# Stick-breaking attention on one core: three sets of head buffers, and scores and softplus made two heads ahead

### Which function is being tuned?

```python
def stick_breaking_attention(q, k, v):          # 12 heads of 64, S = 256
    # A[t,s] = sigmoid(z_ts) * prod_{s<j<t} (1 - sigmoid(z_tj)), s < t ; o_t = sum_s A[t,s] v_s
    for blk in range(S // SB_BLOCK):            # blocks of 128 queries
        z = jnp.einsum('bhtd,bhsd->bhts', qb, kb) * scale
        mask = s_pos[None, :] < t_pos[:, None]
        neg_log_1m_beta = jnp.where(mask, jax.nn.softplus(z), 0.0)
        rest = lax.cumsum(neg_log_1m_beta, axis=3, reverse=True) - neg_log_1m_beta
        log_a = jax.nn.log_sigmoid(z) - rest
        a = jnp.where(mask, jnp.exp(log_a), 0.0)
        outs.append(jnp.einsum('bhts,bhsd->bhtd', a, vb))
```

### Which lines change?

A third set of head buffers is laid into `HID`, a buffer of the experts' code. Scores and softplus of head 1 are made before the loop, and in iteration h those of head h + 2 instead of h + 1; the waits that protect the buffers follow (three heads back instead of two). The PSUM banks of the scores stay two. GpSimd clears a third AM array.

```diff
--- before.py
+++ after.py
@@ -319,6 +319,7 @@
         QB, KB, VB = ar(0, 6, S), ar(1536, 6, S), ar(3072, NT, MIX)
         QM1 = ar(4608, 2, S)
         SBW = [[ar(5120 + 1536 * z + 384 * k, 384) for k in range(4)] for z in range(2)]
+        SBW.append([HID[:, 384 * k:384 * k + 384] for k in range(4)])
         PN1, PT1 = ar(8192, 4, NT, S), [ar(10240 + 512 * h, 2, S) for h in range(4)]
 
         GB = ar(0, 4, S)
@@ -891,17 +892,18 @@
             yclaim(0)
             yclaim(1)
             z_head(0)
+            z_head(1)
             la = Y[:, 1, 512:1024]
             for h in range(HEADS_B):
                 if h + 3 < 10:
                     unit1(h + 3)
-                if h + 1 < HEADS_B:
-                    z_head(h + 1)
+                if h + 2 < HEADS_B:
+                    z_head(h + 2)
 
                 if h:
                     pe.wait_ge(s["log_a"], h)
                 pe.wait_ge(s["sp_ready"], h + 1)
-                SP = SBW[h % 2][1]
+                SP = SBW[h % 3][1]
                 diag, sp_diag = (v[:, 0:384].rearrange("p (a b) -> p a b", b=P)[:, 0:3:2, :] for v in (la, SP))
                 pe.matmul(diag, NSUF[:, :], sp_diag, start=True, stop=True)
                 pe.matmul(la[:, P:S], NSUF[:, :], SP[:, P:S], start=True, stop=False)
@@ -912,7 +914,7 @@
                         have(3 * (hh // 4) + 2)
                     r, c = slice(64 * (hh % 2), 64 * (hh % 2) + 64), hh // 2
                     o = Y[r, c // 4, (c % 4) * S:(c % 4 + 1) * S]
-                    AM = SBW[hh % 2][3]
+                    AM = SBW[hh % 3][3]
                     w = slice(hh * 64, (hh + 1) * 64)
                     pe.matmul(o[:, 0:P], VB[:, 0, w], AM[:, 0:P], start=True, stop=True)
                     pe.matmul(o[:, P:S], VB[:, 0, w], AM[:, P:S], start=True, stop=False)
@@ -1487,25 +1489,26 @@
 
 
             def soft(h):
-                A = SBW[h % 2][0]
+                A = SBW[h % 3][0]
                 act.wait_ge(s["z_full"], h + 1)
-                if h >= 2:
-                    act.wait_ge(s["sp_ready"], h - 1)
+                if h >= 3:
+                    act.wait_ge(s["sp_ready"], h - 2)
                 after(act.activation(A, PB[:, 2 + h % 2, 0:384], ACT.Abs))
                 after(act.activation(A, A, ACT.Exp, scale=-1.0))
                 act.activation(A, A, ACT.Ln, bias=COLS[:, 0:1]).then_inc(s["sp_act"], 1)
 
             table(LOG_EXP_SET)
             soft(0)
+            soft(1)
             for h in range(HEADS_B):
                 if h + 3 < 10:
                     unit1(h + 3)
-                if h + 1 < HEADS_B:
-                    soft(h + 1)
+                if h + 2 < HEADS_B:
+                    soft(h + 2)
                 act.wait_ge(s["log_a"], h + 1)
-                EA, AM = SBW[h % 2][2:4]
-                if h >= 2:
-                    act.wait_ge(s["so_full"], h - 1)
+                EA, AM = SBW[h % 3][2:4]
+                if h >= 3:
+                    act.wait_ge(s["so_full"], h - 2)
                 did(act.activation(AM[:, P:S], EA[:, P:S], ACT.Exp))
                 ea = EA.rearrange("p (a b) -> p a b", b=P)[:, 0:3:2, :]
                 act.activation(ea, ea, ACT.Exp).then_inc(s["ea_done"], 1)
@@ -2246,9 +2249,9 @@
 
             def soft(h):
 
-                A, SP, LS = SBW[h % 2][0:3]
-                if h >= 2:
-                    dve.wait_ge(s["am_ready"], h - 1)
+                A, SP, LS = SBW[h % 3][0:3]
+                if h >= 3:
+                    dve.wait_ge(s["am_ready"], h - 2)
                 dve.wait_ge(s["sp_act"], h + 1)
                 did(dve.scalar_tensor_tensor(out=LS, in0=PB[:, 2 + h % 2, 0:384], scalar=0.0, in1=A, op0=ALU.min, op1=ALU.subtract))
                 after(dve.scalar_tensor_tensor(out=SP, in0=PB[:, 2 + h % 2, 0:384], scalar=0.0, in1=A, op0=ALU.max, op1=ALU.add))
@@ -2581,9 +2585,9 @@
             gates(0)
             norm(0, 21 + 4)
             pool.wait_ge(s["w_used"], 21 + 48)
-            for z in range(2):
+            for z in range(3):
                 ins = pool.memset(SBW[z][3], 0.0)
-                if z:
+                if z == 2:
                     ins.then_inc(s["am_zero"], 1)
                 else:
                     after(ins)
```

### What did one profiled run look like?

How to read it: one execution, slowest core, us unless ns; L and a number is a source line. 1 busy time by engine, 2 the same in 40 slices (tenths; PEclk the granted TensorE clock), 3 DMA queues, 4 the chain that set the end, 5 groups by cost and what they waited for, 6 DMA issues and landing times.

```text
span 1740.0 us, 28897 instructions
## 1 busy us (share of the span) xinstructions
PE 1684.6 (97%) x11787; PEld 1548.7 (89%) x11787; DVE 1065.8 (61%) x1365; ACT 886.6 (51%) x1221; POOL 82.7 (5%) x127
## 2 busy tenths in 40 slices
PE   8999999999999999999999999999999999999998
PEld 8988899879878998789998978999899998989997
DVE  7766587877556778774545556544555456655554
ACT  6455447756545467553445655443534445353443
POOL 8000020003000200000000000000000000000000
PEclk9999999999999999999999999999999999999999
DMA  8540858956207689655554335555465555555552
GB/s 262 157 145 25 278 194 289 340 194 194 73 1 237 231 276 334 217 171 175 191 191 131 126 105 169 192 187 176 143 195 192 185 181 163 173 170 180 182 193 73
DMA packets 236782, 317.24 MB, mean 182 GB/s; under 512 B 5593, under 2 KB 210736, under 8 KB 236688
## 3 DMA queue, kind: packets, MB, share of 16 engines
q1 hardware_dynamic: 234112, 309.09, 54.0%
q0 software_dynamic: 2576, 6.83, 1.4%
HBM read 314.84 MB, written 1.06 MB: 182 GB/s over the span
## 4 chain that ended last, share of the span: by engine, by line
PE 88%; DVE 7%; ACT 3%; issue 1%; DMA 1%; SPq 0%; DVEq 0%; ACTq 0%
PE PB L389 18%; PE PB L391 17%; PE PB L390 17%; PE Y L389 7%; PE Y L390 7%; PE Y L391 7%; PE PB L581 2%; PE PB L582 2%; PE PB L583 2%; DVE LO L1694 1%; PE Y L795 1%; ACT HI L1122 1%; PE PB L680 1%; DVE ST L1771 1%; PE Y L624 1%
## 5 line engine op out<-in xcount | busy, mean ns | idle before, releaser
L1694 DVE TENSOR_TENSOR LO<-RAW,HI 128x1024 fp32r<-128x1024 f32 (+2 forms) x488 | 570.7, 1214 | 268.9 <-ACT HI L1122 267.7
L389 PE MATMUL PB<-XTH,HI 128*128 128x256 f32 x2128 | 606.4, 285 | 11.1 <-DVE XTL L1743 7.3
L390 PE MATMUL PB<-XTL,HI 128*128 128x256 f32 x2128 | 603.4, 284 | 0.0
L391 PE MATMUL PB<-XTH,LO 128*128 128x256 f32 x2128 | 603.4, 284 | 0.0
L1122 ACT ACTIVATE HI<-RAW 128x1024 fp32r<-128x1024 f32 (+2 forms) x488 | 478.8, 1034 | 211.6 <-PE PB L391 174.2
L389 PEld LDWEIGHTS PB<-XTH,HI 128*128 128x128 f32 x2128 | 409.6, 193 | 17.3 <-DVE XTL L1743 8.3
L390 PEld LDWEIGHTS PB<-XTL,HI 128*128 128x128 f32 x2128 | 409.7, 193 | 1.6
L391 PEld LDWEIGHTS PB<-XTH,LO 128*128 128x128 f32 x2128 | 409.6, 192 | 0.0
L389 PE MATMUL Y<-HI,HH 128*128 128x512 f32 x384 | 150.2, 391 | 1.1 <-DVE HL L1714 1.1
L390 PE MATMUL Y<-LO,HH 128*128 128x512 f32 x384 | 150.0, 391 | 0.0
L391 PE MATMUL Y<-HI,HL 128*128 128x512 f32 x384 | 149.4, 389 | 0.0
(11 more groups left out here) (433 smaller groups left out, 2408.5 us busy)
## 6 DMA issues: line engine op xcount, KB each, us to landing
RAW<-in_ffn_pre_w_gate SPq DMA_DIRECT2D x22, 1024.0 KB, 5.3
RAW<-in_ffn_pre_w_up SPq DMA_DIRECT2D x22, 1024.0 KB, 5.4
RAW<-in_ffn_pre_w_down SPq DMA_DIRECT2D x22, 1024.0 KB, 4.8
RAW<-in_ffn_post_w_gate SPq DMA_DIRECT2D x22, 1024.0 KB, 5.4
RAW<-in_ffn_post_w_up SPq DMA_DIRECT2D x22, 1024.0 KB, 5.3
RAW<-in_ffn_post_w_down SPq DMA_DIRECT2D x22, 1024.0 KB, 4.9
AR<-in_w_gate SPq DMA_DIRECT2D x18, 1024.0 KB, 6.5
RAW<-in_w_down SPq DMA_DIRECT2D x18, 1024.0 KB, 5.2
```

The costliest lines, as they stand in the source:

```text
L389: pe.matmul(out_ap, ah, bh, start=start, stop=False)
L390: pe.matmul(out_ap, ah, bl, start=False, stop=False)
L391: return pe.matmul(out_ap, al, bh, start=False, stop=stop)
L1694: ins = dve.tensor_tensor(LO[:, slot, c], raw_of(n.u)[0][:, c], HI[:, slot, c].bitcast(F32), ALU.subtract)
```

### How fast was the old version?

| what | value |
|---|---|
| median of 3 runs | 1745.88 us (1744.0 to 1746.05) |
| the profiled execution's own time | 1741.69 us |
| its span in the profile | 1740.0 us |
| PE (TensorE) busy | 1684.6 us, 97% |
| DVE (VectorE) busy | 1065.8 us, 61% |
| ACT (ScalarE) busy | 886.6 us, 51% |
| chain that ended last, by engine | PE 88%, DVE 7%, ACT 3% |

### What happened to the run time?

The edit hardly moved the run time (-0.30%).

The changed kernel takes 1741.34 us (median of 20 runs, 1736.98 to 1746.46) against 1745.9 us of the kernel before (median of 20 runs): a ratio of 0.9970, 95% interval 0.9960 to 0.9979, that is 5.2 us less, between 3.7 and 7.0 (the two medians themselves lie 4.6 us apart). It is faster, in the first series by more than 0.2%.

What follows compares the result with a forecast made beforehand. TensorE was taken to bound the heads while units are left, softplus waits to slow iterations 7 to 11. 1.4 + 2.5 - 0.85 = 3.0 us (0.17%) gained gave 1742.9 us, range 1741.3 to 1744.6.

Steps and rivals of the forecast that it cites:

- The bound and the mechanism: Heads: TensorE bounds while units are left; in iterations 7 to 11 sums wait for VectorE's softplus, which leaves the loop.
- the strongest way to a slower kernel: Longer ScalarE and VectorE queues delay weight splits; seven units wait about 0.9 us each, 6.3 us; slower by over 0.2%: 0.04.
- the start of head 7's sums: Iteration 7: sums wait only for head 6's addition, starting at about 474.3 instead of 475.66, a gain of 1.4 us.
- the heads behind it: From head 7's sums to head 11's: 10.5 us instead of 12.97, a gain of 2.5 us.
- the scores moved ahead of the loop: Head 1's scores move to where TensorE is full, costing 0.85 us more before the last unit ends.
- the work behind the heads: What follows the heads hangs on the last head's output and moves with it.

Runs made afterwards that it cites:

- the one with a wait of 3.52 us: Three buffer sets, scores and ScalarE's softplus passes two heads ahead, VectorE's passes one head ahead, against the kernel before; ratio 1.0012 (1.0000 to 1.0025).

### Why was the prediction wrong?

The forecast was 1742.9 us, no change beyond 0.2% being the likeliest; measured were 1741.34 us, at the lower end of the range of 1741.3 to 1744.6, and a ratio of 0.9970 (0.9960 to 0.9979). The gain has two parts, and the forecast held one of them.

- **The bound and the mechanism were right.** It was said that TensorE is full while weight units are left, that the gain lies in the five iterations that hold head work only, and that the sums there waited for a softplus standing behind the addition on VectorE. (The stretch from 455 to 466 us that was read for it, with TensorE busy for 11.00 of 11.00 us, lies in iterations 5 and 6, not 4 and 5; they too hold a unit.) The weight splits were not held up, which was named as the strongest way to a slower kernel: from the scores in iteration 1 to those in iteration 6 it is 474.79 - 431.45 = 43.34 us, 469.55 - 426.22 = 43.33 before. After the change the sums of head 7 wait 0.99 us instead of 2.48, and for the addition; from there to the sums of head 11 it takes 10.70 us instead of 12.97. With the third set of buffers alone the sums of head 7 still waited 2.48 us, and with only ScalarE's half of the softplus made earlier the sums still waited for VectorE's half and the last two heads stood 3.58 us apart: it is VectorE's half, taken out of the loop, that counts.
- **The sum was close for the heads.** Forecast were 1.4 us for the start of head 7's sums, 2.5 us for the heads behind it and 0.85 us against it for the scores moved ahead of the loop, 3.0 in all. Measured were 1.5 and 2.3 us, 0.5 us against them, and 3.2 in all.
- **The price of the moved scores was another thing than forecast.** The scores of head 1 cost nothing: with heads 0 and 1 back to back the next product starts 0.85 us behind the first scores, exactly as with head 0 alone (412.61 - 411.76 before, 417.33 - 416.48 after). The 0.5 us are a new wait: the scores of head 2 need the bank of head 0 and stand 0.47 us until the last step of head 0's softplus on VectorE ends. That the sum came so close owes something to luck: a term of 0.85 us was wrong in its cause and stood for another of 0.5.
- **The step that failed: head 7's wait was priced by its own length alone.** The sum had 1.4 us for the earlier start of head 7's sums, and no term for TensorE's clock. It was read from the one profiled execution, which had its full clock throughout the heads, and was taken off the median of three timed executions, though most executions hold more half clock than it: of 58 timed later, 55 lie below the 0.997 of that profile in their mean clock. In the run with the third set alone, whose wait ahead of head 7 is that of the kernel before, the granted clock fell from 1.00 to 0.50 inside that 2.48 us wait, for 10.2 us, and TensorE left the heads 3.5 us later than in the trace of before. What the forecast said of the work behind the heads, that it moves with the last head's output, held: between executions of the same mean granted clock the changed kernel is 2.7 to 3.8 us faster as a whole.

The main cause of the measured outcome is that the softplus no longer stands in TensorE's waits in the last five heads: that is worth 3.2 us in the trace, and as much in whole executions of the same clock (1737.25 us against 1740.44 at a mean granted clock of 0.998). The rest, which the forecast lacked, goes with the clock. Over 32 executions of the changed kernel the mean granted clock is 0.9947, over 58 timed ones of the kernel before 0.9934. From 1740.44 us at 0.998 and 1748.0 at 0.992 a thousandth of it is worth 1.3 us, which makes 1.6 us of the difference, an estimate. 3.2 + 1.6 = 4.8 us, against 5.2 (3.7 to 7.0) measured in a series in which the clock of the kernel before is not on record.

That the half clock hangs on the one wait ahead of head 7 is shown by counts. In the kernel before with idle products put into that wait alone, which left the end of the heads where it was (79.77 us behind the first scores against 79.76), 5 of 12 executions had a mean clock of 0.997 or more, so none of those long stretches; in the kernel before it was 4 of 59. The other way round, the changed kernel with only this wait put back to 2.48 us had none of 12, where the changed kernel had 10 of 32. Over all kernels it is 4 of 91 with the long wait and 18 of 56 without.

How much time the wait brings in this way is loosely known. Filling it alone lowered the mean time by 1.6 us and filling the waits of all the last five heads by 1.5, but the intervals (ratios of 0.9977 to 1.0001 and 0.9974 to 0.9999) reach to nearly nothing. And the third set alone, with the old wait, lowered the mean time by 1.9 us through a higher mean clock, 0.9945 against 0.9930. So the mean clock also moves for reasons that no run here shows.

Where the half clock fell in executions that were not profiled is not seen, only their mean clock, and the counts take in stretches elsewhere: the profiled execution of the changed kernel with the wait put back kept its full clock in the heads and has a mean of 0.996 all the same.

The Trainium skill's page "TensorE: Matmul & The Clock Gate", section "Part 1: The HAM clock gate", says that TensorE's clock is gated by an activity monitor, with 1.2 and 2.4 GHz as its two states, and that this monitor's window runs free of the kernel's start, so that the same kernel can differ from one run to the next. The traces agree: the granted clock in the heads is 1.00 or 0.50 (0.52 where a stretch that is averaged holds both), and the same 2.48 us wait brought the half clock in the run with the third set alone and not in the profiles of the kernel before and of the one with the wait restored.

A hint stood in the profile of before: its own execution took 1741.69 us, 4.2 us less than the median of 1745.88. Had the forecast asked what the other executions hold that the profiled one lacks, it could have had a term for it.

### What carries over to other kernels?

Look first at the stretch in which the filler work has run out: there a head's own chain sets the pace, and the depth of the pipeline has to be enough for that stretch, not for the one before it. Where the profiled execution is faster than the median, the trace may lack something that the other executions have; look for TensorE's longest waits and price a stretch at half clock beside the wait itself. A few idle products that fill a wait without moving the work behind it tell the two apart. And compare executions of the same mean granted clock: here that gave the 3 us of the new order, where the means of runs with the same waits differed by 1.9 us.

### What did the runs show of the hardware?

- TensorE's clock can fall inside a wait of 2.48 us, ahead of which the engine was busy for 8.00 of 8.00 us. It did so in one of three profiled executions with this wait, for 10.2 us at 0.50, and in the one with a wait of 3.52 us, for 13.65 us. In the four profiles with a wait of 0.99 us or less in its place the clock stayed at 1.00 through the heads.
- What a stretch of 10.2 us at 0.50 costs differs: 3.5 us in the heads, where TensorE waits for other engines, and 4.3 us at 175 us, where it is busy for all of the 10.20 us.
- Scores of two heads that lie on different halves of the partitions (64 rows each) ran side by side. Four records for two heads took 0.71 us, where two for one head took 0.70 before, and the next product starts 0.85 us behind the first in both:

```profile
416.48 0.71 PE L887 MATMUL PB<-AR 64*128 64x256 f32 x4
...
417.33 0.39 PE L390 MATMUL PB<-XTH,HI 128*128 128x256 f32 x1
```

  The Trainium skill's page "TensorEngine Tiling (Array Packing)", section "Key Properties", says that different tiles of the array can load weights and multiply in parallel; this trace agrees.
